# Order of the weight loads in the first expert turns of a mixture-of-experts block

## What was changed

In the straight code the order of the issues of the first three pairs is another. "Lower rows" are rows 0 to 3 of an even expert and 0 to 4 of an odd one. Before, the order was: lower 2, upper 1, lower 3, upper 2, upper 3, and by the loop lower 4, upper 4, lower 5, upper 5. After, it is: lower 2, upper 1, lower 3, upper 2, lower 4, upper 3, lower 5, upper 4, upper 5, and the loop begins at the fourth pair (experts 6 and 7) in its order as before. Every load still waits for the same release of its buffer and goes to the same buffer; TensorE's code is untouched.

```diff
-            for u in (0, 2):
-                sp.wait_ge(ring_used[u + 1], 1)
-                load_rows(2, u)
...
-            for e in (2, 3):
-                sp.wait_ge(ring_used[5], e)
-                if e == 2:
-                    load_rows(2, 4)
-                else:
-                    load_row(3, 5, ring[:, 5, :], ring_in[5])
-                sp.wait_ge(ring_used[7], e)
-                load_rows(e, 6)
-                for u in (8, 10):
-                    sp.wait_ge(ring_used[u + 1], e)
-                    load_down(e, u)
+            def low_even(e, turn):
+                for u in (0, 2):
+                    sp.wait_ge(ring_used[u + 1], turn)
+                    load_rows(e, u)
+
+            def low_odd(e, turn):
+                for u in (0, 2):
+                    sp.wait_ge(odd_used[u + 1], turn)
+                    load_odd_rows(e, u)
+                sp.wait_ge(odd_used[4], turn)
+                load_row(e, 4, odd_unit[4], odd_in[4])
+
+            def high_even(e, turn):
+                for u in (4, 6):
+                    sp.wait_ge(ring_used[u + 1], turn)
+                    load_rows(e, u)
+                for u in (8, 10):
+                    sp.wait_ge(ring_used[u + 1], turn)
+                    load_down(e, u)
+
+            def high_odd(e, turn):
+                sp.wait_ge(ring_used[5], turn)
+                load_row(e, 5, ring[:, 5, :], ring_in[5])
+                sp.wait_ge(ring_used[7], turn)
                 load_rows(e, 6)
                 for u in (8, 10):
-                    sp.wait_ge(ring_used[u + 1], e)
+                    sp.wait_ge(ring_used[u + 1], turn)
                     load_down(e, u)
+
+            low_even(2, 1)
+            high_odd(1, 1)
+            low_odd(3, 1)
+            high_even(2, 2)
+            low_even(4, 2)
+            high_odd(3, 3)
+            low_odd(5, 2)
+            high_even(4, 4)
+            high_odd(5, 5)
             sp.wait_ge(*done("dve", "pairs"))
             n_pairs = sp.value_load(pairs[0:1, 0:1], min_val=E // 2, max_val=MAXIT // 2)
             e_reg = sp.alloc_register("pair_of_experts")
-            with sp.Fori(2, n_pairs) as j:
+            with sp.Fori(3, n_pairs) as j:
...
-                for u in (0, 2):
-                    sp.wait_ge(ring_used[u + 1], turn)
-                    load_rows(e_even, u)
...
+                low_even(e_even, turn)
+                high_even(e_even, turn_even)
+                low_odd(e_odd, turn)
+                high_odd(e_odd, turn_odd)
```

More of the change, by code:

```diff
@@ L342, in _ @@
             load_row(1, 4, odd_unit[4], odd_in[4])
-            for u in (0, 2):
-                sp.wait_ge(ring_used[u + 1], 1)
-                load_rows(2, u)
[L347 to L350, removed]
-            for u in (8, 10):
-                sp.wait_ge(ring_used[u + 1], 1)
-                load_down(1, u)
-            for u in (0, 2):
[L355 to L358, removed]
-            for e in (2, 3):
-                sp.wait_ge(ring_used[5], e)
-                if e == 2:
-                    load_rows(2, 4)
-                else:
-                    load_row(3, 5, ring[:, 5, :], ring_in[5])
-                sp.wait_ge(ring_used[7], e)
+            def low_even(e, turn):
[19 more added lines that the diff above has]
+                sp.wait_ge(ring_used[7], turn)
                 load_rows(e, 6)
                 for u in (8, 10):
-                    sp.wait_ge(ring_used[u + 1], e)
+                    sp.wait_ge(ring_used[u + 1], turn)
                     load_down(e, u)
+            low_even(2, 1)
[7 more added lines that the diff above has]
+            high_odd(5, 5)
             sp.wait_ge(*done("dve", "pairs"))
```

## The computation

```python
def _moe(h, router_w, router_b, w1, b1, w2, b2):
    logits = (h @ router_w + router_b).astype(jnp.float32)
    top_val, top_idx = lax.top_k(logits, TOP_K)          # 4 of 32
    gate = jax.nn.softmax(top_val, axis=-1)
    ...
    for e in range(N_EXPERTS):
        gu = h @ w1[e] + b1[e]                           # w1[e]: 1024 x 2048
        g_lin, up = jnp.split(gu, 2, axis=-1)
        ...
        act = (up + 1.0) * (g_lin * jax.nn.sigmoid(SWIGLU_ALPHA * g_lin))
        out = out + comb[..., e:e + 1] * (act @ w2[e] + b2[e])   # w2[e]: 1024 x 1024
    return out
```

## The kernel as it stood

| | |
|---|---|
| time, median of 3 runs | 1170.28 us (1170.03 to 1171.97) |
| profiled execution | 1173.14 us, its span 1171.4 us |
| TensorE (PE) busy | 1126.6 us, 96% of the span |
| DMA | 437.35 MB, mean 373 GB/s |
| chain that ended last, by engine | PE 55%, DMA 42%, DVE 1%, ACT 1% |
| of it, loads of the ring | 41% |
| PE waits for loads of the ring | 21.6 us, 19 times |

### One profiled run, no edit

How to read it: one execution, slowest core, us unless ns; L and a number is a source line. 1 busy time by engine, 2 the same in 40 slices (tenths; PEclk the granted TensorE clock), 3 DMA queues, 4 the chain that set the end, 5 groups by cost and what they waited for, 6 DMA issues and landing times.

```text
span 1171.4 us, 13482 instructions
## 1 busy us (share of the span) xinstructions
PE 1126.6 (96%) x5567; PEld 502.6 (43%) x5567; DVE 262.6 (22%) x545; ACT 173.9 (15%) x281; POOL 39.5 (3%) x52
## 2 busy tenths in 40 slices
PE   9999999999999999999999999999999999999996
PEld 8999845333333333333333333333333333333345
DVE  3755113012111111111111111111111111111144
ACT  4446202100000000000000000000000000000044
POOL 0160020000000000000000000000000000000000
PEclk9999998999999999999999999999999999999999
DMA  8555874798999999999999999999999999999960
GB/s 267 175 173 176 353 267 180 283 429 325 427 427 430 427 427 426 430 429 428 427 429 427 429 427 428 426 429 429 427 426 429 428 429 427 429 426 428 429 290 37
DMA packets 51533, 437.35 MB, mean 373 GB/s; under 512 B 5141, under 2 KB 21017, under 8 KB 24601
## 3 DMA queue, kind: packets, MB, share of 16 engines
q1 hardware_dynamic: 50680, 434.18, 89.4%
q0 software_dynamic: 832, 2.89, 0.7%
HBM read 436.00 MB, written 1.05 MB: 373 GB/s over the span
## 4 chain that ended last, share of the span: by engine, by line
PE 55%; DMA 42%; DVE 1%; ACT 1%; issue 0%; SPq 0%; POOL 0%; DVEq 0%; POOLq 0%; ACTq 0%
DMA ring<-in_exp_w 41%; PE bank L1314 21%; PE bank L1348 8%; PE bank L1043 7%; PE bank L1280 2%; PE bank L1301 2%; PE bank L1251 2%; PE bank L1205 2%; PE bank L1378 2%; PE bank L1173 1%; PE bank L1162 1%; PE bank L1258 1%; PE bank L1232 1%; DMA stream<-in_w_out 1%; PE bank L1017 1%; ACT work L633 1%
## 5 line engine op out<-in xcount | busy, mean ns | idle before, releaser
L1314 PE MATMUL bank<-ring,work 128*64 128x512 f32 x1408 | 311.7, 593 | 21.6 <-DMA ring<-in_exp_w 21.6
L1348 PE MATMUL bank<-ring,work 128*64 128x512 f32 x1024 | 227.6, 597 | 6.4 <-ACT work L633 6.4
L1314 PEld LDWEIGHTS bank<-ring,work 128*64 128x64 f32 x1408 | 99.1, 137 | 228.8 <-issue 184.7
L629 ACT ACTIVATE work<-work 128x512 f32<-128x512 f32 x32 | 20.2, 630 | 765.7 <-DVE work L918 765.7
L1348 PEld LDWEIGHTS bank<-ring,work 128*64 128x64 f32 x1024 | 70.8, 137 | 141.2 <-issue 128.6
L1314 PE MATMUL bank<-stream,work 128*64 128x512 f32 x512 | 112.6, 592 | 0.0
L894 DVE COPY work<-bank 128x512 f32<-128x512 f32 x32 | 22.1, 692 | 302.1 <-PE bank L1348 302.1
L915 DVE COPY work<-ident 128x64 f32 (+1 forms) x32 | 6.2, 195 | 348.4 <-PE bank L1314 348.4
L1043 PE MATMUL bank<-parts 128*128 128x256 f32 x672 | 82.8, 286 | 0.0
L1043 PEld LDWEIGHTS bank<-parts 128*128 128x128 f32 x672 | 82.3, 195 | 0.7 <-issue 0.7
L1314 PEld LDWEIGHTS bank<-stream,work 128*64 128x64 f32 x512 | 36.7, 137 | 73.2 <-issue 73.2
(11 more groups left out here) (204 smaller groups left out, 692.0 us busy)
## 6 DMA issues: line engine op xcount, KB each, us to landing
ring<-in_exp_w SPq DMA_DIRECT2D x144, 2048.0 KB, 22.4
stream<-in_exp_w SPq DMA_DIRECT2D x32, 2048.0 KB, 27.6
work<-in_exp_w SPq DMA_DIRECT2D x16, 1024.0 KB, 33.9
ring<-in_exp_w SPq DMA_DIRECT2D x16, 1024.0 KB, 25.4
stream<-in_w_in SPq DMA_DIRECT2D x15, 1024.0 KB, 8.2
stream<-in_w_out SPq DMA_DIRECT2D x2, 2048.0 KB, 8.4
stream<-in_ple_gate_w SPq DMA_DIRECT2D x2, 2048.0 KB, 23.3
stream<-in_w_branch_pool SPq DMA_DIRECT2D x1, 2048.0 KB, 9.3
```

The costliest lines, as they stand in the source:

```text
L1314: last = mm(ps[q * SLOT:(q + 1) * SLOT, :], xgT[:, k % 4, k // 4, :], rows[:, n * HALF:(n + 1) * HALF], start=False, stop=(k == KD - 1), s ...
L1348: last = mm(y_ps[q * SLOT:(q + 1) * SLOT, :], actT[:, k % 4, k // 4, :], w2u[:, k % 2, q * HALF:(q + 1) * HALF], start=(k == 0), stop=(k = ...
```

## On the chip

Run time stayed within half a per cent, down by 0.23%.

| | before | after |
|---|---|---|
| median of 10 runs each | 1170.67 us | 1168.99 us (1166.31 to 1170.00) |
| ratio, 95% interval | | 0.9977 [0.9967, 0.9986] |
| profiled execution, its span | 1173.14, 1171.4 us | 1169.80, 1168.0 us |
| PE waits for loads of the ring | 21.6 us | 19.0 us |

By the ratio of the runs the change makes the kernel 0.23% faster (0.14% to 0.33%), about 2.7 us; forecast were 3.2 us. The two medians of the table are only 1.7 us apart, 0.14%, the small end of that interval.

A forecast was written before the change was run, and what follows sets the result against it. Weight traffic through the DMA was taken to set the end. Of some 6 us closed in the hole about 3 are lost again, leaving at most 11.0 - 7.8 = 3.2 us: 1170.3 - 3.2 = 1167.1 us, range 1166.0 to 1169.2.

The forecast's parts named there:

- the end is set by weight traffic: From about 560 us every turn waits for weights; ring loads are 41% of the chain of waits.
- some 6 us of the hole close: At 268 to 296 us, 7.1 us of DMA time are unused; issuing expert 4's lower rows earlier closes some 6 us.
- about 3 of the 6 us are lost again at expert 5's down rows: New hole at 341 to 346 us: issue stays at 344.13, so the lead is at most 11.0 - 7.8 = 3.2 us.
- The size: At the kernel's end, 3.2 us gained: 1170.3 - 3.2 = 1167.1 us.
- The slower case that was named: Expert 4's down rows, landing near 336 us, come late for matmuls at 340 to 344: 1173 us; chance of slower 0.04.

## Looking back

### Why the prediction was right

**The main cause.** The kernel gained 0.23% (interval 0.14% to 0.33%; 3.0 us in the traces) because 4 MB of weight loads, expert 4's lower rows, are issued at 268.6 us instead of 293.1 us and fill a stretch in which the DMA had run short of work. The DMA limits the late turns and moves 428 GB/s from 420 to 1100 us in both kernels, so what it is ahead arrives at the end in full: 3.0 and 3.1 us at the down rows of experts 6 and 7, 3.0 us at the last landing. At 268 to 296 us it moved 319 GB/s before and 428 after. With expert 4's rows alone moved, the trace gained 1.7 us; with expert 5's rows alone moved, the DMA still ran at 319 GB/s there and the trace lost 0.4 us. So expert 4's rows make the gain; expert 5's rows raise it from 1.7 to 3.0 us by keeping the DMA filled at 296 to 316 us. The times of these two kernels lie within 0.1% of the kernel before (0.9992 each), so it is the traces, one of each kernel, that tell them apart.

**Step: the end is set by weight traffic.** Right. The chain of waits shows it; TensorE's busy share, 96% of the span in both kernels, does not. After the change the first wait for weights in the chain stands at 615.67 instead of 559.93 us. A turn of matmuls takes 28.06 us and its 12.6 MB need 29.4 us at 428 GB/s, so the DMA falls back 1.3 us for each expert, and 3 us ahead are about two turns.

**Step: some 6 us of the hole close.** About 1 us low, without harm to the sum, in which the 6 us are no term. The trace shows the hole closed in full, 319 to 428 GB/s over 28 us, which is 7.1 us. When the next two holes were closed as well, by issuing the lower rows of experts 6 and 7 early too, the trace gained 5.98 us, with a small hole left at 400 to 404 us (266 GB/s, 4 x (1 - 266/428) = 1.5 us). So the first hole is worth more than the 6.0 us gained there: 6.0 and 1.5 are 7.5 us, against the 7.1 counted.

**Step: about 3 of the 6 us are lost again at expert 5's down rows.** Right, and it is what turned an easy "6 us" into a good number. These rows are issued when matmuls of expert 4 have released their buffers, and that time is not moved by the DMA as long as TensorE waits for no load there, as before and after the change. The DMA reaches them early, finds nothing, and waits: 229 GB/s at 340 to 348 us, where it was 433. The first of them landed 7.6 us after its issue instead of 11.0. With expert 6's lower rows put in front, the hole was gone there (425 GB/s) and the gain rose to 4.7 us; it then stopped at expert 6's down rows, which landed after 7.7 us where it had been 12.3. Each cap was forecast from the kernel before in the same way: time to landing in a filled queue, less time to landing in an empty one. The forecasts 3.2, 4.4 to 4.6 and 5.8 to 6.1 us met 3.0, 4.7 and 6.0 us. Where only expert 4's rows were moved, 2.1 us were forecast by adding up transfers and 1.7 came in the trace; the cap rule, taken at expert 4's first down rows (9.6 us to landing before, 7.7 in that kernel), gives 1.9.

**The size.** The forecast 3.2 us were 0.2 us too many by the trace. In an empty queue the first load lands a little quicker and the second 5.4 us behind it (9.6 us after its own issue at 347.1), not 4.9. The second is the better one to read: 12.5 us before, 9.6 after, 2.9 us. The forecast 1167.1 us was 1.9 us under the median of 1168.99: 0.4 us because it was taken from the lower of the two medians of before (1170.28, and 1170.67 in the longer series), and the rest because the medians are 1.7 us apart where the trace gained 3.0. The range of 1166.0 to 1169.2 held the median, by 0.2 us at its upper end. The traces bear the size out; the times alone, 0.14% to 0.33% or 1.6 to 3.9 us, fit it loosely.

**The slower case that was named.** It was expert 4's down rows coming late for TensorE. The second of their two loads landed at about 336 us (issued near 319.3, 16.8 us to landing), before the matmuls that read them began at 339.9, and TensorE waited for no load between 255 and 420 us. The danger is real, though: with expert 5's lower rows put ahead while the hole stayed open, expert 4's upper rows came late and TensorE waited 1.5 us.

**What the Trainium skill says of this.** The Trainium skill, "DMA: Bandwidth & Descriptors", section "Anatomy of one DMA — SWDGE (gpsimd) path", states that DMA engines do not wait on semaphores; the sequencer that issues the DMA waits, before it dispatches. The trace agrees: before, nothing went out between 279.23 and 287.89 us, where the next load waited for its buffer, and the DMA ran at 184 GB/s between 284 and 288 us, while two loads behind it had free buffers (in the changed kernel they went out from 268.56 on). The same section of the Trainium skill gives about 2.0 us of fixed cost for a DMA issued by GpSimd. These loads of 2 MB, issued by SyncE into an empty queue, show 7.4 to 7.8 us, less 4.9 us of transfer 2.5 to 2.9 us, and the measured figure is the one to use here. The Trainium skill, the same page, section "Specifications", gives a fabric ceiling of 435 GB/s; the 428 GB/s of the filled stretches lie just under it.

### What to carry to other kernels

When one engine issues all loads in order, look for stretches where the DMA's rate drops although buffers are free, and for the issue that blocks them; moving ready loads ahead of it gains only if the DMA sets the end. Then walk on through the queue in its new order and take, at each later issue whose time is fixed by compute, its time to landing less that of a load into an empty queue: the smallest of these slacks caps the gain, and a hole closed here opens again there. Where a moved load now goes ahead of an issue, its transfer adds to the slack of that issue: expert 4's first down rows had 9.6 - 7.7 = 1.9 us, which capped the kernel without expert 5's early rows, and took 15.3 us with them ahead. Also check that what is pushed back still arrives before it is read.

### What the hardware showed that was not expected

The scatter of the times is larger than the effects: the 29 runs of the kernel before beside the experiments lie between 1169.4 and 1175.7 us. A difference that goes with it stands in the traces: how long TensorE's clock stays at its lower level (1.2 of 2.4 GHz, granted 0.50) in the router stage, just ahead of the experts. The windows at 192 to 200 us in the kernel before:

```profile
192.00:196.00 4.00, 4.00 (x14) 2.96 (x13) 1.55 (x9) 0.00 (x0) 0.00 (x0) 0.50 0.33 135
196.00:200.00 4.00, 4.00 (x11) 0.82 (x9) 1.73 (x15) 0.00 (x0) 0.00 (x0) 0.72 0.01 2
```

and in the kernel with only expert 4's rows moved:

```profile
192.00:196.00 4.00, 4.00 (x20) 2.10 (x20) 2.93 (x21) 0.00 (x0) 0.00 (x0) 1.00 0.35 147
196.00:200.00 4.00, 4.00 (x18) 1.84 (x15) 1.00 (x4) 1.13 (x3) 0.00 (x0) 1.00 0.01 4
```

In both traces the clock was full at 184 to 188 us, with TensorE busy 3.34 of 4 us, and then fell (0.50 and 0.57 at 188 to 192 us). In the second it came back earlier, and the first expert's matmuls began at 203.3 instead of 206.4 us in the chain, 3.1 us that have nothing to do with the order of the loads. The runs of that kernel fall into groups, among them 1171.4 us (five runs of granted clock 0.990) and 1168.7 us (three of 0.993). That the length of this stretch is what parts them is likely, but not shown, as each kernel has one trace.

The runs can be compared at the same granted clock, which is given in steps of 0.001; one step goes with 0.4 to 2.5 us in the kernel before (median 1175.5 us at 0.990 with three runs, 1173.0 at 0.991 with seven, 1172.6 at 0.992 with two, 1170.8 at 0.993 and 1170.2 at 0.994 with eight each). Gained against the kernel before, where a group has two runs or more:

| moved ahead | at the same clock | in the trace |
|---|---|---|
| expert 4's lower rows | 4.1 us at 0.990, 2.1 at 0.993, 1.9 at 0.994 | 1.7 us |
| expert 5's | -0.5 us at 0.994 (nine runs) | -0.4 us |
| those of 4 and 5, the change (another series) | 3.6 us at 0.991, 2.9 at 0.993 | 3.0 us |
| those of 4, 5 and 6 | 6.9 us at 0.990, 6.2 at 0.992 | 4.7 us |
| those of 4, 5, 6 and 7 | 5.6 us at 0.994 | 6.0 us |

This way the times, too, tell expert 4's rows from expert 5's. They do not give the sizes of the last kernels: the one with three groups of rows comes out above its trace, and the groups of 0.990 and 0.992 in the kernel before have only three and two runs.
